# Short convolution in PSUM, score shift split from PSUM, and moved slab loads in an eight-core hybrid decoder layer

## Chip, cores and metric

The kernel runs on the 8 cores of one Trainium2 chip. Each core has TensorE (PE; its weight loads are PEld), VectorE (DVE), ScalarE (ACT), GpSimd (POOL) and SyncE (SP), which here issues almost all DMAs. The metric is the device time in microseconds of the slowest core; lower is better. No data pass between cores: each one projects keys and values for the whole sequence and then works on its own 256 tokens.

## What is computed

All is float32. The matrix products run as three fp32r products of high and low parts (hi·hi + hi·lo + lo·hi). Shapes: SEQ 2048, D_MODEL 1024, 8 heads of 64, 512 convolution channels, D_FF 2816.

```python
h = rmsnorm(x, g_mix); z = h @ w_in                 # gb, gc, xc, q, k, v, forget logit
y_conv = gb * causal_dwconv(gc * xc, w_conv)        # width 3, one weight per channel
F = cumsum(log_sigmoid(f_logit + b_f))
p = softmax(q.k / 8 + F[t] - F[s], causal); y_attn = p @ v
mix = concat(rmsnorm(y_conv, g_conv_out), rmsnorm(y_attn, g_attn_out))
x = x + mix @ w_o
u = causal_dwconv(rmsnorm(x, g_ffn) @ w_up, w_ffn_conv); a, g = u
out = rmsnorm(x + (silu(g) * a) @ w_down, g_final)
```

The normalisation of x is applied after the projection: a product in PSUM is multiplied by `rstd`, the inverse root mean square of each token.

## The kernel before

Three blocks follow each other, with a barrier of all engines between them.

**`project`** (0 to about 225 us) makes keys and values of all tokens, then the core's own 260 columns: four q tiles and the first `EARLY_CONV` = 5 of the 12 tiles of the convolution. The 12 are, for each of four groups of 128 channels i, the parts 0 (`c_gate`), 1 (`x_in`) and 2 (`b_gate`). Products go around six PSUM banks.

**`attend`** (about 225 to 370 us) makes the 7 other convolution tiles and then eight heads of attention. Its order is written out by slots: 64 slots, 8 per head, 2 key tiles in each, with 12 slots ahead of slot 0. In a slot PE does the first scores (L1068) of the group 12 slots ahead, whose running maximum DVE keeps in `run_max` (L1254, L1256), up to three pieces of a convolution tile (L84 to L86), the scores proper (L1087, L1088) and the weighted sums of the values (L1131 to L1133) of four slots before. ACT takes the exponentials `p_sb` and their high parts `p_hi`; the low parts `p_lo` are made on POOL (L1035) or DVE (L1287). After a head's last maximum PE turns it (L1054 is the causal bar's product, L1109 the turn of the shift), and DVE reduces it to `neg_max`, copies the high part into `shift` (L1273) and subtracts for the low part (L1275). DVE divides each pair of heads at the slots `DIVIDE_SLOTS` of a head (L1296, L1298).

**`mix_and_feed`** (370 to 603 us) is the output projection, the gated MLP and the last norm.

**Slabs.** All weights pass as slabs of 512 KB through one ring: SP loads `w_raw` (6 places), ACT makes `w_hi` (L194), POOL subtracts for `w_lo` (L201), PE uses them from 4 places. The load of a slab waits for the `w_lo` six slabs before; `w_hi` waits until PE has used the slab four before. `AHEAD` says how many of the core's own slabs are split inside `project`; the rest follow at the start of `attend`, and the last three at the slots `SLAB_SLOTS`. The slabs of the output projection are `in_w_o`.

**The convolution.** `Conv.scale` (L228) multiplies a tile in PSUM by `rstd` into SBUF, `Conv.convolve` makes `prod` = `c_gate`·`x_in` (L238), three taps into `conv_mixed` (L246, L248) and the product with `b_gate` into `y` (L252), all on DVE from and to SBUF.

**SP's queue in `attend`** is in program order: for head h the keys (`k_b`, `q_b`, `q_c`) of head h+1, then the wide keys (`k_a`, `q_a`) and the values (`v_h`) of head h. From head 2 on each waits until the head two (keys: three) before is used up.

## Time and profile before

| | us |
|---|---|
| three timed runs | 606.01 (median), 605.05 to 610.4 |
| the profiled execution | 604.63 |
| its span, slowest core (core 1) | 602.8 |
| spans of the 8 cores | 596.3 to 602.8 |
| busy on core 1: PE, PEld | 572.7 (95%), 545.5 (90%) |
| DVE, ACT, POOL | 363.2 (60%), 307.6 (51%), 275.0 (46%) |
| bytes moved by DMA | 104.22 MB |

Times are microseconds from the span's start on core 1 unless another core is named. A row of a timeline gives start, duration, engine, line, operation, out<-in by the program's names, shape, and in brackets the idle time of the engine before it and what ended that. `xN` means N instructions in a row. PEclk in the windows is the share of TensorE's clock that was granted; the two levels are 2.4 and 1.2 GHz.

### The profile page before, as it was taken

What the parts mean: (1) busy time and instruction counts of PE and PEld (TensorE: products, weight loads), DVE (VectorE), ACT (ScalarE), POOL (GpSimd) and SP (SyncE); (2) the same over time, 40 slices, a digit from 0 to 9 for tenths busy, and PEclk for the clock granted to TensorE, in tenths of its full rate; (3) what the DMA queues carried; (4) which work ended last, traced back from release to release, by engine and by line L of the source; (5) the groups of instructions that cost most, each with busy time, mean ns of one, the idle gap of its engine ahead of it and who ended that gap; (6) DMA issues with size and microseconds to landing.
All of it is one profiled execution on the core that took longest, in us unless ns stands there. A gap on an engine that the chain in (4) does not pass through costs nothing. (4 is left out here: it accounts for less than half of the span.)

```text
span 602.8 us, 10941 instructions; the slowest of 8 cores (596.3 to 602.8 us)
## 1 busy us (share of the span) xinstructions
PE 572.7 (95%) x4250; PEld 545.5 (90%) x4250; DVE 363.2 (60%) x589; ACT 307.6 (51%) x498; POOL 275.0 (46%) x169
## 2 busy tenths in 40 slices
PE   6999899999999987989999999998999999999995
PEld 5899799899998987988988988998999999999995
DVE  2565765565813655687798975676455545554553
ACT  5826145044132622168976787675545555555432
POOL 3841030030007877237564563776555655564402
PEclk9999999999999998899999999997999999999996
DMA  8576253533475798979889970884755545545001
GB/s 232 193 188 193 97 204 124 140 146 134 129 256 157 193 226 181 228 247 215 190 196 213 242 166 11 254 264 117 227 184 211 177 155 193 211 172 178 1 2 70
DMA packets 50443, 104.22 MB, mean 173 GB/s; under 512 B 5404, under 2 KB 25532, under 8 KB 50236
## 3 DMA queue, kind: packets, MB, share of 16 engines
q1 hardware_dynamic: 50104, 103.26, 59.0%
q8 instruction: 34, 0.56, 0.4%
q10 hardware_dynamic: 288, 0.27, 0.1%
q14 instruction: 17, 0.14, 0.1%
HBM read 84.32 MB, written 19.19 MB: 172 GB/s over the span
## 5 line engine op out<-in xcount | busy, mean ns | idle before, releaser
L201 POOL TENSOR_TENSOR w_lo<-w_raw,w_hi 128x1024 fp32r<-128x1024 f32 (+1 forms) x72 | 173.9, 2428 | 138.3 <-ACT w_hi L194 130.3
L194 ACT ACTIVATE w_hi<-w_raw 128x1024 fp32r<-128x1024 f32 (+1 forms) x72 | 75.4, 1058 | 59.3 <-PE psum L86 52.3
L84 PE MATMUL psum<-h_hi,w_hi 128*128 128x258 f32 x352 | 101.4, 288 | 2.8 <-DVE ff_lo L1764 2.8
L86 PE MATMUL psum<-h_hi,w_lo 128*128 128x258 f32 x352 | 100.8, 286 | 0.0
L85 PE MATMUL psum<-h_lo,w_hi 128*128 128x258 f32 x352 | 100.4, 285 | 0.0
L1035 POOL TENSOR_TENSOR p_lo<-p_sb,p_hi 128x516 fp32r<-128x516 f32 x37 | 49.6, 1345 | 52.0 <-ACT p_hi L1176 51.6
L84 PE MATMUL psum<-w_hi,x_hi 128*128 128x260 f32 x256 | 73.1, 285 | 0.0
L86 PE MATMUL psum<-w_hi,x_lo 128*128 128x260 f32 x256 | 72.3, 283 | 0.0
L85 PE MATMUL psum<-w_lo,x_hi 128*128 128x260 f32 x256 | 72.1, 282 | 0.0
L84 PEld LDWEIGHTS psum<-h_hi,w_hi 128*128 128x128 f32 x352 | 67.9, 193 | 3.0 <-issue 2.9
L85 PEld LDWEIGHTS psum<-h_lo,w_hi 128*128 128x128 f32 x352 | 68.1, 194 | 0.0
L86 PEld LDWEIGHTS psum<-h_hi,w_lo 128*128 128x128 f32 x352 | 67.9, 193 | 0.0
L481 POOL TENSOR_TENSOR k_lo<-k_f,k_hi 128x512 fp32r<-128x512 f32 (+1 forms) x20 | 24.7, 1239 | 88.0 <-ACT k_hi L596 87.9
L84 PE MATMUL psum<-x_hi,wk_hi 128*128 128x512 f32 x128 | 51.6, 403 | 3.2 <-DVE x_lo L667 3.2
L1170 ACT ACTIVATE p_sb<-psum 128x516 f32<-128x516 f32 x64 | 38.3, 598 | 30.6 <-PE psum L1088 27.0
L86 PE MATMUL psum<-x_hi,wk_lo 128*128 128x512 f32 x128 | 50.6, 395 | 0.0
L85 PE MATMUL psum<-x_lo,wk_hi 128*128 128x512 f32 x128 | 50.5, 394 | 0.0
L1576 PE MATMUL psum<-ff_lo,dn_hi 128*128 128x256 f32 x176 | 49.8, 283 | 0.0
L1578 PE MATMUL psum<-ff_hi,dn_lo 128*128 128x256 f32 x176 | 49.7, 282 | 0.0
L1574 PE MATMUL psum<-ff_hi,dn_hi 128*128 128x256 f32 x176 | 49.3, 280 | 0.0
L1754 DVE SCALAR_TENSOR_TENSOR u_sb<-psum,w_ffn_conv,u_sb 128x256 f32<-128x256 f32 x88 | 36.8, 477 | 20.3 <-ACT u_sb L1659 20.2
L84 PEld LDWEIGHTS psum<-w_hi,x_hi 128*128 128x128 f32 x256 | 48.2, 188 | 0.6 <-issue 0.2
(196 smaller groups left out, 1539.9 us busy)
## 6 DMA issues: line engine op xcount, KB each, us to landing
w_raw<-in_w_up SPq DMA_DIRECT2D x44, 512.0 KB, 6.4
dn_raw<-in_w_down SPq DMA_DIRECT2D x22, 512.0 KB, 5.0
v_d<-v_st SPq DMA_DIRECT2D x16, 512.0 KB, 2.7
w_raw<-in_w_own SPq DMA_DIRECT2D x16, 512.0 KB, 7.2
v_h<-v_d SPq DMA_DIRECT2D x8, 1024.0 KB, 9.9
x_raw<-in_x_chunks SPq DMA_DIRECT2D x15, 512.0 KB, 7.2
k_hi_d<-k_hi SPq DMA_DIRECT2D x16, 256.0 KB, 2.6
k_lo_d<-k_lo SPq DMA_DIRECT2D x16, 256.0 KB, 3.3
```

Source lines behind the costliest of these rows:

```text
L84: nc.tensor.matmul(out, l_hi, r_hi, start=start and n == 0, stop=False)
L85: nc.tensor.matmul(out, l_hi, r_lo, start=False, stop=False)
L86: last = nc.tensor.matmul(out, l_lo, r_hi, start=False, stop=stop and n == len(parts) - 1)
L194: self.nc.scalar.activation(hi, raw, ACT.Copy).then_inc(self.hi_ready, 1)
L201: self.nc.gpsimd.tensor_tensor(lo, raw, hi.bitcast(F32), ALU.subtract).then_inc(self.split, 1)
L481: g.tensor_tensor(k_lo[:, n % 2, cols], k_f[:, n % 2, cols], k_hi[:, n % 2, cols].bitcast(F32), ALU.subtract).then_inc(k_split, 1)
L1035: g.tensor_tensor(p_lo[:, n % SPLIT_RING, :, :], p_sb[:, n % P_RING, :, :], p_hi[:, n % SPLIT_RING, :, :].bitcast(F32), ALU.subtract).then ...
L1170: nc.scalar.activation(p_sb[:, n % P_RING, :, :], score_ps(n), ACT.Exp).then_inc(exp_done, 1)
L1574: nc.tensor.matmul(to, dn_hi[:, dn, cols], ff_hi[:, f % 2, :], start=f == 0 and c % 2 == 0, stop=False, skip_group_check=True)
L1576: nc.tensor.matmul(to, dn_hi[:, dn, cols], ff_lo[:, f % 2, :], start=False, stop=False, skip_group_check=True)
L1578: end = nc.tensor.matmul(to, dn_lo[:, dn, cols], ff_hi[:, f % 2, :], start=False, stop=last, skip_group_check=True)
L1754: v.scalar_tensor_tensor(u_sb[:, n % 4, :], psum[:, n % UP_BANKS, HALO - back:HALO - back + OWN], w_conv[:, 2 - back, F * half + f:F * hal ...
```

## The change

- **Convolution in PSUM.** A tile stays in its bank. Part 0 is multiplied by `rstd_sq` = rstd² into the one SBUF tile `c_gate`; part 1 is multiplied by `c_gate` in place, which makes the product; the three taps read that bank; part 2 is multiplied by `rstd` in place and `y` reads it. `x_in`, `b_gate` and `prod` are gone. The taps of a group start after part 1, not after part 2, and PE's reuse of a bank waits for the last reader (`released`). `rstd_sq` is computed once in `project`.
- **Shift from PSUM.** `neg_max` lies in bank 7, so the copy and the subtraction for `shift` read PSUM.
- **Memsets.** The four that prepare `q_b`, `q_c` and `shift` go from POOL to DVE, at the head of `attend`.
- **Slabs.** `AHEAD` falls by one: a slab is split in `attend` instead of `project`. The three late splits move from slots 7, 15, 23 to 31, 39, 47. The six loads of `in_w_o` that followed the loads of head 1 now follow the values of heads 2 (one), 3 (one), 4 (two) and 5 (two).
- **Order of loads.** The keys of head 2 come ahead of the values of head 0. `DIVIDE_SLOTS` goes from 0, 2, 4 to 2, 3, 4.

The diff, cut (the keyword arguments and declarations that go with it are left out):

```diff
+CONV_BANKS = (3, 4, 5, 3, 2, 4, 6)
-AHEAD = FIRST_CONV + EARLY_CONV + PLACES - 2
+AHEAD = FIRST_CONV + EARLY_CONV + 1
...
+    def bank(self, n):
+        return (KV_OUT + KT + n) % RING if n < EARLY_CONV else CONV_BANKS[n - EARLY_CONV]
+    def product(self, n):
+        return self.psum[:, self.bank(n), 0:W]
+    def scale(self, dve, n):
         i, part = n // 3, n % 3
-        if i >= 2:
-            dve.wait_ge(self.step, self.STEPS * (i - 1))
-        to = (self.c_gate, self.x_in, self.b_gate)[part]
-        lo = HALO if part == 2 else 0
-        self.nc.vector.tensor_tensor(to[:, i % 2, :], bank[:, lo:W], self.rstd[:, lo:W], ALU.mult).then_inc(self.scaled, 1)
-    def convolve(self, dve, i, steps=range(STEPS)):
+        v, bank = self.nc.vector, self.product(n)
+        if part == 0:
+            if i >= 1:
+                dve.wait_ge(self.scaled, 3 * i - 1)
+            v.tensor_tensor(self.c_gate[:, :], bank, self.rstd_sq[:, :], ALU.mult).then_inc(self.scaled, 1)
+        elif part == 1:
+            dve.wait_ge(self.scaled, 3 * i + 1)
+            v.tensor_tensor(bank, bank, self.c_gate[:, :], ALU.mult).then_inc(self.scaled, 1)
+        else:
+            gate = bank[:, HALO:W]
+            v.tensor_tensor(gate, gate, self.rstd[:, HALO:W], ALU.mult).then_inc(self.scaled, 1)
+    def convolve(self, dve, i, back):
         v, done = self.nc.vector, self.STEPS * i
-        for step in steps:
-            back = step - 1
-            if step == 0:
-                dve.wait_ge(self.scaled, 3 * i + 3)
-                if i >= 1:
-                    dve.wait_ge(self.step, done)
-                v.tensor_tensor(self.prod[:, :], self.c_gate[:, i % 2, :], self.x_in[:, i % 2, :],
-                                ALU.mult).then_inc(self.step, 1)
-            elif back < TAPS:
-                weight = self.w[:, TAPS - 1 - back, i:i + 1]
-                seen = self.prod[:, HALO - back:HALO - back + Q]
-                dve.wait_ge(self.step, done + step)
-                if back == 0:
-                    v.tensor_scalar(self.mixed[:, :], seen, weight, None, ALU.mult).then_inc(self.step, 1)
-                else:
-                    v.scalar_tensor_tensor(self.mixed[:, :], seen, weight, self.mixed[:, :], ALU.mult,
-                                           ALU.add).then_inc(self.step, 1)
+        dve.wait_ge(self.scaled, 3 * i + (3 if back == TAPS else 2))
+        if done + back > 0:
+            dve.wait_ge(self.step, done + back)
+        if back < TAPS:
+            weight = self.w[:, TAPS - 1 - back, i:i + 1]
+            seen = self.product(3 * i + 1)[:, HALO - back:HALO - back + Q]
+            if back == 0:
+                v.tensor_scalar(self.mixed[:, :], seen, weight, None, ALU.mult).then_inc(self.step, 1)
             else:
-                dve.wait_ge(self.step, done + step)
-                v.tensor_tensor(self.k["y"][:, i, :], self.b_gate[:, i % 2, :], self.mixed[:, :],
-                                ALU.mult).then_inc(self.step, 1)
+                v.scalar_tensor_tensor(self.mixed[:, :], seen, weight, self.mixed[:, :], ALU.mult,
+                                       ALU.add).then_inc(self.step, 1)
+        else:
+            v.tensor_tensor(self.k["y"][:, i, :], self.product(3 * i + 2)[:, HALO:W], self.mixed[:, :],
+                            ALU.mult).then_inc(self.step, 1)
+    def released(self, pe, n):
+        i, part = n // 3, n % 3
+        if part == 0:
+            pe.wait_ge(self.scaled, n + 1)
+        else:
+            pe.wait_ge(self.step, self.STEPS * i + (TAPS if part == 1 else TAPS + 1))
+    def last_in(self, bank, end):
+        return max(n for n in range(end) if self.bank(n) == bank)
...
                 if key == ("k", last, KT - 1):
+                    gate_lows()
                     dve.wait_ge(rstd_copied, 1)
-                    gate_lows()
+                    v.tensor_tensor(conv.rstd_sq[:, :], conv.rstd[:, :], conv.rstd[:, :],
+                                    ALU.mult).then_inc(rstd_copied, 1)
...
-    DIVIDE_SLOTS = (0, 2, 4)
+    DIVIDE_SLOTS = (2, 3, 4)
-    SLAB_SLOTS = (GROUPS - 1, 2 * GROUPS - 1, 3 * GROUPS - 1)
+    SLAB_SLOTS = (4 * GROUPS - 1, 5 * GROUPS - 1, 6 * GROUPS - 1)
+    RAW_O = {2: (0, 1), 3: (1, 2), 4: (2, 4), 5: (4, 6)}
...
-        neg_max = m.sb("neg_max", [P, SPREAD])
+        neg_max = psum[:, 7, SPREAD * P:SPREAD * P + SPREAD]
...
             sp.dma_start(g_out[:, :], a["g_out"]).then_inc(gain_loaded, DMA)
+            load_keys(2)
             load_values(0)
-            load_keys(2)
             load_wide(1)
             load_values(1)
-            for n in range(FIRST_O, FIRST_O + RAW):
-                slabs.load(sp, KV_SLABS + n)
             for h in range(2, HEADS):
...
                 load_wide(h)
                 load_values(h)
+                for n in range(*RAW_O.get(h, (0, 0))):
+                    slabs.load(sp, KV_SLABS + FIRST_O + n)
...
-            g.memset(q_b[SHIFT:ROWS, :, :].bitcast(F32), 1.0)
-            g.memset(q_c[SHIFT:ROWS, :, :].bitcast(F32), 1.0).then_inc(ones_set, 1)
-            pool.wait_ge(ones_set, 1)
-            g.memset(q_c[SHIFT:F_ROW, :, :].bitcast(F32), 0.0).then_inc(ones_set, 1)
-            pool.wait_ge(ones_set, 2)
-            g.memset(shift[:, :, :].bitcast(F32), 0.0).then_inc(shift_zeroed, 1)
...
-                    if CONV_BANKS[n] in CONV_BANKS[:n]:
-                        pe.wait_ge(conv.scaled, EARLY_CONV + CONV_BANKS.index(CONV_BANKS[n]) + 1)
+                    if n > CONV_ALONE and CONV_BANKS[n] != SUM_BANK:
+                        conv.released(pe, conv.last_in(CONV_BANKS[n], EARLY_CONV + n))
...
-                    pe.wait_ge(conv.scaled, EARLY_CONV + max(i + 1 for i, b in enumerate(CONV_BANKS) if
-                                                             b // PAIR == n + 1))
+                    for bank in range(PAIR * (1 + n), PAIR * (2 + n)):
+                        conv.released(pe, conv.last_in(bank, CONV_SLABS))
...
-                        pe.wait_ge(conv.scaled, CONV_SLABS)
+                        conv.released(pe, conv.last_in(SUM_BANK, CONV_SLABS))
...
-            taps = []
+            taps = [(EARLY_CONV // 3, back) for back in range(TAPS)]
             def convolve_some(steps):
                 for _ in range(min(len(taps), steps)):
-                    i, step = taps.pop(0)
-                    conv.convolve(dve, i, [step])
+                    conv.convolve(dve, *taps.pop(0))
             def mix_conv(n):
-                if (EARLY_CONV + n) % 3 == 0:
-                    convolve_some(len([i for i, _ in taps if i <= (EARLY_CONV + n) // 3 - 2]))
+                i, part = (EARLY_CONV + n) // 3, (EARLY_CONV + n) % 3
                 dve.wait_ge(slabs.conv_projected, n + 1)
-                conv.scale(dve, EARLY_CONV + n, conv_ps(n))
-                if (EARLY_CONV + n) % 3 == 2:
-                    taps.extend(((EARLY_CONV + n) // 3, step) for step in range(conv.STEPS))
+                conv.scale(dve, EARLY_CONV + n)
+                if part == 1:
+                    taps.extend((i, back) for back in range(TAPS))
+                elif part == 2:
+                    taps.append((i, TAPS))
...
+            v.memset(q_b[SHIFT:ROWS, :, :].bitcast(F32), 1.0)
+            v.memset(q_c[SHIFT:ROWS, :, :].bitcast(F32), 1.0).then_inc(ones_set, 1)
+            dve.wait_ge(ones_set, 1)
+            v.memset(q_c[SHIFT:F_ROW, :, :].bitcast(F32), 0.0).then_inc(ones_set, 1)
+            v.memset(shift[:, :, :].bitcast(F32), 0.0).then_inc(shift_zeroed, 1)
+            convolve_some(TAPS)
             for n in range(CONV_ALONE):
                 mix_conv(n)
+                convolve_some(1)
```

PE issues the same instructions in the same order. On DVE these rows stand at the end of `project`, from its third convolution tile on (before):

```order
L228 TENSOR_TENSOR b_gate<-psum,rstd_own 128x258
L238 TENSOR_TENSOR prod<-c_gate,x_in 128x260
L246 TENSOR_SCALAR conv_mixed<-prod,w_conv 128x258
L248 SCALAR_TENSOR_TENSOR conv_mixed<-prod,w_conv,conv_mixed 128x258 x2
L252 TENSOR_TENSOR y<-b_gate,conv_mixed 128x258
L228 TENSOR_TENSOR c_gate<-psum,rstd_own 128x260
L228 TENSOR_TENSOR x_in<-psum,rstd_own 128x260
L269 UNCONDITIONAL_BRANCH
```

and these at the same place after the change:

```order
L240 TENSOR_TENSOR psum<-psum,rstd_own 128x258
L252 TENSOR_SCALAR conv_mixed<-psum,w_conv 128x258
L254 SCALAR_TENSOR_TENSOR conv_mixed<-psum,w_conv,conv_mixed 128x258 x2
L257 TENSOR_TENSOR y<-psum,conv_mixed 128x258
L234 TENSOR_TENSOR c_gate<-psum,rstd_own_squared 128x260
L237 TENSOR_TENSOR psum<-psum,c_gate 128x260
L286 UNCONDITIONAL_BRANCH
```

The operation on `prod` is gone, and the taps and `y` have one input in PSUM. At the start of `attend` DVE has, before:

```order
L1227 UNCONDITIONAL_BRANCH
L228 TENSOR_TENSOR b_gate<-psum,rstd_own 128x258
L228 TENSOR_TENSOR c_gate<-psum,rstd_own 128x260
L1254 COPY run_max<-psum 128x516
L238 TENSOR_TENSOR prod<-c_gate,x_in 128x260
L246 TENSOR_SCALAR conv_mixed<-prod,w_conv 128x258
L1256 TENSOR_TENSOR run_max<-run_max,psum 128x516
L248 SCALAR_TENSOR_TENSOR conv_mixed<-prod,w_conv,conv_mixed 128x258 x2
```

and after:

```order
L1240 UNCONDITIONAL_BRANCH
L1314 MEMSET q_b 6x774
L1315 MEMSET q_c 6x774
L1317 MEMSET q_c 2x774
L1318 MEMSET shift 128x210
L252 TENSOR_SCALAR conv_mixed<-psum,w_conv 128x258
L254 SCALAR_TENSOR_TENSOR conv_mixed<-psum,w_conv,conv_mixed 128x258 x2
L240 TENSOR_TENSOR psum<-psum,rstd_own 128x258
L257 TENSOR_TENSOR y<-psum,conv_mixed 128x258
L234 TENSOR_TENSOR c_gate<-psum,rstd_own_squared 128x260
L1267 COPY run_max<-psum 128x516
```

The memsets are new here and the taps of the second group stand ahead of the first maximum, not between the first and the third. On SP's queue, after the values of head 1, before:

```order
L970 DMA v_h<-v_d 128x16x128
L175 DMA w_raw<-in_w_o 128x1024 x6
L954 DMA k_b<-k_hi_d 64x2x1024
L954 DMA k_b<-gate_rows 2x2048
L954 DMA q_c<-q_hi_d 64x258
```

and after, from the keys' small loads and wide loads of head 2 on to the keys of head 4:

```order
L983 DMA k_a<-k_hi_d 64x2x1024
L983 DMA k_a<-k_lo_d 64x2x1024
L989 DMA v_h<-v_d 128x16x128
L176 DMA w_raw<-in_w_o 128x1024
L973 DMA k_b<-k_hi_d 64x2x1024
L973 DMA k_b<-gate_rows 2x2048
L973 DMA q_c<-q_hi_d 64x258
```

The six slab loads have left the place behind head 1; one now stands between the values of head 2 and the keys of head 4.

## Rows read from the trace of the kernel before

**Rows 1.** Page: first line, two rows of the costliest groups

```profile
span 602.8 us, 10941 instructions; the slowest of 8 cores (596.3 to 602.8 us)
...
L194 ACT ACTIVATE w_hi<-w_raw 128x1024 fp32r<-128x1024 f32 (+1 forms) x72 | 75.4, 1058 | 59.3 <-PE psum L86 52.3
...
L1754 DVE SCALAR_TENSOR_TENSOR u_sb<-psum,w_ffn_conv,u_sb 128x256 f32<-128x256 f32 x88 | 36.8, 477 | 20.3 <-ACT u_sb L1659 20.2
```

**Rows 2.** Windows: us; busy of PE, PEld, DVE, ACT, POOL; PEclk; DMA share; GB/s

```profile
235.00:245.00 10.00, 7.38 (x38) 7.17 (x37) 6.89 (x10) 2.55 (x3) 5.86 (x4) 0.66 1.00 225
...
270.00:358.00 88.00, 82.68 (x665) 78.47 (x664) 72.39 (x115) 70.28 (x135) 53.52 (x42) 1.00 0.93 210
...
340.00:358.00 18.00, 16.91 (x140) 16.16 (x139) 13.40 (x24) 14.68 (x31) 12.68 (x12) 1.00 1.02 260
```

**Rows 3.** Timeline of DVE, end of project: start, duration, idle before

```profile
217.31 0.43 DVE L228 TENSOR_TENSOR b_gate<-psum,rstd_own 128x258 f32<-128x258 f32 x1 [2.42 <-PE psum L86]
...
218.50 2.38 DVE L246 TENSOR_SCALAR conv_mixed<-prod,w_conv 128x258 f32<-128x258 f32 x1
...
220.91 3.02 DVE L248 SCALAR_TENSOR_TENSOR conv_mixed<-prod,w_conv,conv_mixed 128x258 f32<-128x258 f32 x2
...
224.65 0.42 DVE L228 TENSOR_TENSOR x_in<-psum,rstd_own 128x260 f32<-128x260 f32 x1
```

**Rows 4.** Timeline of POOL, 215 to 240 us

```profile
215.77 7.35 POOL L201 TENSOR_TENSOR w_lo<-w_raw,w_hi 128x1024 fp32r<-128x1024 f32 x3 [0.20 <-ACT w_hi L194]
...
227.88 9.60 POOL L201 TENSOR_TENSOR w_lo<-w_raw,w_hi 128x1024 fp32r<-128x1024 f32 x4
```

**Rows 5.** Timeline of PE: start of attend, first scores (L1068)

```profile
225.40 0.36 PE L84 MATMUL psum<-wk_hi,w_hi 128*128 128x260 f32 x1 [2.43 <-PEq L269]
...
232.72 0.51 PE L1068 MATMUL psum<-q_c,k_b 70*128 70x258 f32 x2 [1.33 <-DMA q_b<-gate_rows]
...
238.29 0.80 PE L1068 MATMUL psum<-q_c,k_b 70*128 70x258 f32 x2 [2.62 <-DVE run_max L1256]
...
249.81 0.43 PE L1068 MATMUL psum<-q_c,k_b 70*128 70x258 f32 x2
...
255.86 0.51 PE L1068 MATMUL psum<-q_c,k_b 70*128 70x258 f32 x2
...
262.00 0.47 PE L1068 MATMUL psum<-q_c,k_b 70*128 70x258 f32 x2 [0.39 <-DVE run_max L1256]
...
265.09 0.51 PE L1068 MATMUL psum<-q_c,k_b 70*128 70x258 f32 x2 [1.06 <-DVE run_max L1254]
```

**Rows 6.** Timeline of DVE, two taps inside attend

```profile
235.30 2.33 DVE L246 TENSOR_SCALAR conv_mixed<-prod,w_conv 128x258 f32<-128x258 f32 x1
...
262.84 1.58 DVE L248 SCALAR_TENSOR_TENSOR conv_mixed<-prod,w_conv,conv_mixed 128x258 f32<-128x258 f32 x1
```

**Rows 7.** Waits of PE, 270 to 362 us: total, times, longest

```profile
PE psum L1109 <- DVE shift L1275: 2.1, 2, 1.3
...
PE psum L1068 <- DVE run_max L1256: 1.8, 3, 1.0
...
PE psum L1087 <- DMA k_a<-k_lo_d: 1.1, 1, 1.1
```

**Rows 8.** Timeline of SP's queue in attend

```profile
228.16 0.50 SPq L954 DMA_DIRECT2D q_c<-gate_rows  x1
...
248.43 8.98 SPq L175 DMA_DIRECT2D w_raw<-in_w_o  x6
```

**Rows 9.** w_raw loads, issued at 248.43; then at 256.50 and 256.98

```profile
DMA to landing us min/median/max: 12.7/12.7/12.7
...
DMA to landing us min/median/max: 10.4/10.8/11.2
```

**Rows 10.** DMA issues by form: count, KB each, median us to landing

```profile
k_a<-k_hi_d SPq DMA_DIRECT2D x8, 512.0 KB, 5.7
...
k_a<-k_lo_d SPq DMA_DIRECT2D x8, 512.0 KB, 7.6
```

More of the change, by code:

```diff
@@ L204, with __init__ @@
 class Conv:
-    def __init__(self, nc, m, k):
-        self.nc, self.k = nc, k
-        self.c_gate = m.sb("c_gate", [P, 2, W])
-        self.x_in = m.sb("x_in", [P, 2, W])
-        self.b_gate = m.sb("b_gate", [P, 2, Q])
-        self.prod = m.sb("prod", [P, W])
+    STEPS = TAPS + 1
+    def __init__(self, nc, m, k, psum):
+        self.nc, self.k, self.psum = nc, k, psum
+        self.c_gate = m.sb("c_gate", [P, W])
         self.mixed = m.sb("conv_mixed", [P, Q])
@@ L215, in __init__ @@
         self.rstd = m.sb("rstd_own", [P, W])
+        self.rstd_sq = m.sb("rstd_own_squared", [P, W])
         self.scaled = m.sem("conv_scaled")
         self.step = m.sem("conv_step")
[L219 to L228 removed]
@@ L771, in _ @@
                     dve.wait_ge(projected, n + 1)
-                    conv.scale(dve, key[1], ring_bank(n))
-                    if key[1] % 3 == 2 and key[1] + 1 < EARLY_CONV:
-                        conv.convolve(dve, key[1] // 3)
+                    if key[1] == 0:
+                        dve.wait_ge(rstd_copied, 2)
+                    conv.scale(dve, key[1])
+                    if key[1] % 3 == 2:
+                        for back in range(conv.STEPS):
+                            conv.convolve(dve, key[1] // 3, back)
                 else:
@@ L926, in score_ps @@
             return psum[:, PAIR * (1 + n % 2):PAIR * (2 + n % 2), 0:Q]
-        def conv_ps(n):
-            return psum[:, CONV_BANKS[n], 0:W]
         @block.sync
@@ L1042, in conv_piece @@
                     pe.wait_ge(slabs.split, KV_SLABS + first + n + 1)
-                    if CONV_BANKS[n] in CONV_BANKS[:n]:
-                        pe.wait_ge(conv.scaled, EARLY_CONV + CONV_BANKS.index(CONV_BANKS[n]) + 1)
+                    if n > CONV_ALONE and CONV_BANKS[n] != SUM_BANK:
+                        conv.released(pe, conv.last_in(CONV_BANKS[n], EARLY_CONV + n))
                 (hi, lo), (x_hi, x_lo) = slabs.place(first + n), slabs.own_x()
-                end = split_product(nc, conv_ps(n), [(hi[:, c, :], lo[:, c, :], x_hi[:, c, :], x_lo[:, c, :])], c == 0,
+                end = split_product(nc, conv.product(EARLY_CONV + n), [(hi[:, c, :], lo[:, c, :], x_hi[:, c, :], x_lo[:, c, :])], c == 0,
                                     c == C - 1)
@@ L1805, in build @@
         slabs = Slabs(nc, m, a)
-        conv = Conv(nc, m, k)
+        conv = Conv(nc, m, k, psum)
         project(nc, k, a, d, psum, slabs, conv)
```

3 lines of the change are left out of this document (removed).

## The prediction

> **What bounds the kernel now.** I read the page first: the slowest core takes 602.8 us and TensorE (PE) is busy 95% of it [rows 1]; the profiled execution took 604.63 us, 1.8 more than the span, and the three timed runs have a median of 606.01. With PE at 95% the only time to be had is where PE stands still or runs at a lower clock. The table of windows shows both in one place: from 235 to 245 us PE was granted 0.66 of its clock, so most of that stretch ran at 1.2 instead of 2.4 GHz, while 270 to 358 us has full clock, 82.7 us of work in 88 and a DMA share of 0.93 [rows 2]. So I looked at the engines around 215 to 270 us and at the queue behind it.
>
> At the end of `project` VectorE (DVE) has the convolution of the first channel tile. A product from PSUM takes 0.43 us, but the tap from `prod` takes 2.38 us and the next two 3.02 us [rows 3]. GpSimd (POOL) runs subtractions of 2.45 us one after another, from 215.77 to 223.12 [rows 4], and the slow taps end when a POOL instruction ends: 215.77 plus two is 220.67, and the first tap is over at 220.88. A tap with one input in PSUM (L1754) takes 0.48 us on average, 88 times, although POOL is busy beside it [rows 1]. DVE ends at 225.07; PE, idle for 2.43 us, starts `attend` at 225.40 [rows 3, 5]. Ten us later it repeats: the tap at 235.30 takes 2.33 us, until POOL's four subtractions end at 237.48, and PE waits 2.62 us for the running maximum queued behind it [rows 4, 5, 6].
>
> **The lock.** The Trainium skill, page SBUF — State Buffer, section "SBUF: two separate sides", calls the pair of ports between DVE and GpSimd an exclusive lock, held for the whole instruction, which a DVE instruction with two SBUF inputs or in a two-port mode needs. This trace agrees, by the two ends just named.
>
> **The change, part by part.**
>
> *End of project.* PE had finished at 225.40 − 2.43 = 222.97. The three taps now read PSUM and are done before the last two tiles arrive, so DVE has one operation of 0.43 us left after PE: 223.40, plus the 0.33 us that the barrier took before (225.07 to 225.40) gives 223.73 to 223.8. Gain 1.6 us. One slab leaves this block, so POOL ends 2.4 us earlier, at 220.7, and does not bound it. The new square of `rstd` has two SBUF inputs and can be locked out for one subtraction, 2.4 us; it lies in the q products, six PSUM banks ahead of PE. I cost it at nothing; were the cover gone it would be up to 2.4.
>
> The Trainium skill, page VectorE: DVE Perf Modes, section on the TRN2 errata, speaks against PSUM sources: its table charges 62 cycles more than for SBUF, by its figures an estimated 1.0 us of DVE time over 16 instructions. The rows show 0.43 and 0.48 us for PSUM operands; by the page DVE would be busier, by the rows not, and either hides in slots where DVE waits for PE.
>
> *Start of attend.* PE's second tile now needs a slab that was split in `project` before. It needs 1.06 us on ScalarE [rows 1] and 2.4 on POOL, so it is ready 3.6 us after the block starts and PE wants it at about 2.9: a wait of 0.7. That is covered, because the first score waits for head 0's keys: it started 7.32 us after the block in the trace, of which 1.33 were idle [rows 5]. The four memsets go from POOL to DVE. SyncE (SP) issues the load that waits for them at 228.16, 2.8 us in [rows 8]. A DVE memset isn't in the trace. Three times 0.43 us (260 elements) bounds one of 774 elements at 1.3, three of them at 3.9, that is 1.1 us late; the lower bound is no delay. I take none, since a memset reads nothing and needs no fixed latency for reading; 0 to 1.1 goes to the range. Zero, then, for the stretch up to the first score.
>
> *First scores.* The first score starts at 232.72, the ninth at 249.81: 17.1 us for eight slots. The next four take 6.05 us (to 255.86), 1.5 each [rows 5]. Taps from PSUM of 0.5 us fit beside the 0.7 us maximum, so I give the eight slots 12.2 us: gain 4.9. It includes the wait of 2.62 and the low clock, worth 10 × (1 − 0.66) = 3.4 [rows 2]; the two overlap.
>
> *Head 0.* A last tap, 1.58 us instead of 0.5, delays the maximum: 262.00 to 265.09 is 3.1 us for a slot of 1.5 [rows 5, 6]. The taps are now finished before. Gain 1.4.
>
> *Heads 1 to 7.* PE waits 2.1 us for the shift's split, twice, 1.8 us for maxima and 1.1 us for `k_a` [rows 7]. The shift now comes from PSUM: −2.1. The three slabs' subtractions move from heads 0 to 2 to heads 3 to 5 and the divisions away from them: the 1.8 stays, as other locks of the same kind do.
>
> *The slabs' loads.* This part speaks against the change. In the trace six slabs of 512 KB were asked for in one burst, from 248.43 to 257.4 [rows 8]. The first landed at 248.43 + 12.7 = 261.1, the last at 256.98 + 11.2 = 268.2 [rows 9]: 1.4 us each. They now stand inside heads 2 to 5, each right in front of the next head's keys. There the share is 0.93; the fullest stretch shows 1.02 [rows 2], so 88 × (1.02 − 0.93) = 7.9 us are free. Six slabs bring 8.4 us: +0.5 over the old length, and then the queue and not PE sets the pace, so the 2.1 us of the shift are lost. The bounds are −2.1 (all hidden) and, with slabs at 2.6 us, 15.6 − 7.9 = +7.7; 2.6 is what `k_a` of the same size shows (7.6 − 5.7 plus the 0.6 us between their issues) [rows 10]. I take +0.5, by the rows of the slabs themselves. "In order of use" only swaps loads that land many us before they are needed: 0.
>
> **Sum.** −1.6 − 4.9 − 1.4 + 0.5 = −7.4. Against the profiled 604.6 that is 597.2, against the median 606.0 it is **598.6 us**.
>
> **Rivals.**
> - *All loads hidden.* The heads keep −2.1: −10.0, 596.0. For it: the burst's slabs took only 1.4 us each and the sum misses by half a microsecond; against: 8.4 us is more than 7.9, and every gap would have to be filled.
> - *Queue at the full price.* A slab costs `k_a`'s 2.6 us: −7.9 + 7.7 = −0.2, 605.8. Every head's keys come late, PE waits at the first score of heads 4 to 7. Half of that price gives about 602.
> - *The low clock stays.* The idle time before the first scores is still 0.8 + 0.7 + 0.75 us, and PE may be granted 1.2 GHz for half as long as before: +1.7, 600.3. For it: the clock fell here before; against: it fell in the trace after 2.43, 1.33 and 2.62 us of idling.
> - *Memsets locked out.* If POOL's first subtraction gets in between, the third memset waits 2.4 us and head 0's keys with it: −7.4 + 2.4 = −5.0, 601.0. Against it: an instruction without an input should not need POOL's read port.
> - *Slower.* The free 7.9 us can't be used, because each slab is asked for when the values already fill the queue and the free time lies elsewhere; at 2.6 us each, +15.6 − 7.9 = +7.7, 613.7. It is slower than before from 1.3 us per slab on if nothing is free, so the room decides; that the share falls to 0.93 on average between the heads' bursts speaks against it.
> - *The change doesn't do what it says.* If PSUM operands were locked as well, only the loads would count; the 0.48 us of L1754 excludes that.
>
> **How the numbers follow.** Forecast (597 to 600.2) 0.50; all hidden 0.12; queue at half to full price 0.16; low clock stays 0.12; memsets 0.05; slower 0.05, of which 0.04 by over 1%. To leave no more than 0.2 outside, the range goes from the hidden case less the spread of runs, 595, to within the full price, 604.5. A change of about 1% is what a measurement of this kernel can tell from none. Below 599.95 lie the forecast but for its upper edge (0.47) and the hidden case (0.12): faster 0.59. Slower 0.04, the rest, 0.37, within 1%.
>
> **What would show it.** Right: `attend` starts about 1.6 us earlier; no DVE tap over 0.7 us; nine first scores within 12.5 us; no PE wait for the shift over 0.3 us. Queue: PE waits on keys or `k_a` of 0.5 to 2.5 us in heads 3 to 7, with a DMA share near 1 from head 2 to head 7. Wrong: DVE memsets over 1.3 us, or the ninth first score no earlier than 247; or, for the loads, heads 2 to 7 as much as 2 us shorter or over 4 us longer.

## The result and the profile after

The kernel became slower by about 1%: 613.2 us (median of 20 executions) against 605.5 (median of 20 of the kernel before), a ratio of 1.0093 with a 95% interval of 1.0071 to 1.0114. The forecast was 598.6, between 595 and 604.5. In some executions, whatever the kernel, the cores of one die or both run at a lower granted clock and the time is longer, 7 of these 20 and 1 of the 20 before; the ratios and the means over executions leave them out, and so left the two medians are 612.6 and 605.3.

The profiled execution took 608.43 us, the shortest of its 20; its cores span 599.9 to 606.7. All rows below are of core 1 where no other core is named, as before. Over 13 executions of the changed kernel the mean of the eight cores is 604.6 us and the slowest core 610.2; 17 of the kernel before, taken on another occasion (that of ctl below), have 601.4 and 606.0. The kernel before took about 2 us longer on that occasion than beside the changed kernel (means of 607.9 and 606.0), so these two differences, 3.2 and 4.2, are likely too small; the ratio stands for 5.6 us.

The first two lines of the page, of core 4:

```profile
span 606.7 us, 10954 instructions; the slowest of 8 cores (599.9 to 606.7 us)
...
PE 575.2 (95%) x4250; PEld 546.7 (90%) x4250; DVE 353.9 (58%) x590; ACT 308.2 (51%) x498; POOL 272.9 (45%) x165
```

The windows that answer to [rows 2], with 320 to 330 us added (columns as there):

```profile
235.00:245.00 10.00, 8.96 (x59) 8.75 (x60) 5.18 (x9) 2.55 (x3) 6.17 (x4) 0.83 1.02 200
270.00:358.00 88.00, 78.98 (x612) 75.72 (x611) 62.63 (x106) 64.51 (x121) 48.17 (x37) 0.94 0.99 226
320.00:330.00 10.00, 5.91 (x30) 5.87 (x31) 2.54 (x4) 4.02 (x8) 1.27 (x1) 0.66 1.04 208
```

The start of `attend` is better: PE works 9.0 instead of 7.4 us of the first window, at a higher granted clock. In the heads it is the other way round: 79.0 us of work where there were 82.7, the DMA share up from 0.93 to 0.99, and a stretch at 0.66 of the clock that was not there. The third window in the kernel before:

```profile
320.00:330.00 10.00, 8.73 (x74) 8.40 (x73) 8.82 (x14) 7.11 (x14) 5.14 (x4) 1.00 1.04 238
```

PE's waits from 270 to 362 us, to be held against [rows 7] (the wait for head 7's `k_a`, 1.4 us, ends just behind the window, at 362.7):

```profile
PE psum L1081 <- DMA q_b<-gate_rows: 6.4, 3, 4.2
PE psum L1081 <- DVE run_max L1269: 2.2, 3, 0.9
PE psum L1081 <- DVE run_max L1267: 0.4, 1, 0.4
```

The wait for the shift is gone, as meant. In its place stand three waits for a head's keys, 6.4 us; all eight cores have such waits, between slots 32 and 56 of the table below. The timeline of PE (L1081 are the first scores):

```profile
225.45 0.36 PE L84 MATMUL psum<-wk_hi,w_hi 128*128 128x260 f32 x1 [0.81 <-PEq L286]
...
229.07 0.39 PE L84 MATMUL psum<-wk_hi,w_hi 128*128 128x260 f32 x1 [0.51 <-POOL w_lo L202]
...
235.48 0.51 PE L1081 MATMUL psum<-q_c,k_b 70*128 70x258 f32 x2 [3.26 <-DMA q_b<-gate_rows]
...
256.06 0.51 PE L1081 MATMUL psum<-q_c,k_b 70*128 70x258 f32 x2 [1.08 <-DVE run_max L1269]
...
290.38 0.50 PE L1081 MATMUL psum<-q_c,k_b 70*128 70x258 f32 x2 [1.57 <-DMA q_b<-gate_rows]
...
324.09 0.80 PE L1081 MATMUL psum<-q_c,k_b 70*128 70x258 f32 x2 [4.15 <-DMA q_b<-gate_rows]
```

The barrier costs 0.81 us instead of 2.43 [rows 5], the missing slab 0.51. At 324.09 PE comes from 4.15 us of idling, and the window from 320 to 330 shows what follows: until 329 us its matmuls of 258 columns take 0.42 us and start 0.21 us apart, instead of 0.28 and 0.12. The DVE rows say why the start got faster (compare [rows 3]): every tap takes about 0.5 us, and a memset of 774 elements 0.70. It holds on every core: in the first profile of the kernel before 39 of the 128 operations on `prod` and `conv_mixed` of the eight cores took over 0.7 us, up to 2.68; of the 96 taps of the changed kernel none took over 0.49, and POOL was at work beside 70 of them.

```profile
219.27 0.48 DVE L252 TENSOR_SCALAR conv_mixed<-psum,w_conv 128x258 f32<-128x258 f32 x1
219.86 1.09 DVE L254 SCALAR_TENSOR_TENSOR conv_mixed<-psum,w_conv,conv_mixed 128x258 f32<-128x258 f32 x2
...
225.63 0.70 DVE L1314 MEMSET q_b<- 6x774 f32 x1 [0.51 <-PEq L286]
```

SyncE's queue around the keys of head 6, first in the changed kernel, then in the kernel before:

```profile
304.67 0.39 SPq L989 DMA_DIRECT2D v_h<-v_d  x1
305.10 6.63 SPq L176 DMA_DIRECT2D w_raw<-in_w_o  x2
311.90 0.58 SPq L973 DMA_DIRECT2D k_b<-k_hi_d  x1
```

```profile
306.99 0.39 SPq L970 DMA_DIRECT2D v_h<-v_d  x1
313.57 0.57 SPq L954 DMA_DIRECT2D k_b<-k_hi_d  x1
```

The issue of a slab behind 1 MB of values holds SyncE for 6.2 us (the second for 0.4). That looks like the reason why the keys were late, but it isn't: they had to wait for their place in any case. SyncE's waits say so, for 311 to 312.2 us of the changed kernel and for 306 to 314.5 of the kernel before:

```profile
SPq L973 <- PE psum L1067: 0.2, 1, 0.2
```

```profile
SPq L954 <- PE psum L1054: 6.2, 1, 6.2
```

In both kernels the keys are asked for as soon as PE is done with the head three before, and so it is on the eight cores of the changed kernel in 36 of 40 cases. What differs is what stands in the queue ahead of them. The first of the slabs lands 11.4 us after its issue began, at 316.5, the second 9.0 after its own, at 320.3; PE's wait for the keys, behind both, ends at 324.0. The Trainium skill, page DMA: Bandwidth & Descriptors, section "Queues, rings and completion order", says that each DMA engine consumes the descriptors of a ring in ring order; the trace agrees, since these landings follow the order of the issues.

One table for all runs: the mean over the eight cores of each profiled execution, in us, worked out from PE's rows. A slot is the time from one pair of first scores to the next; slot 0 here is the first of the 64, so slot 24 begins with the first scores of head 3 (in the kernel's own count, as in `SLAB_SLOTS`, that is slot 12). Single profiles of one kernel differ by 1 us and more in a column.

| | project | barrier | to first score | slots 0-8 | 8-16 | 16-24 | 24-40 | 40-56 | 56 to end of attend | mix_and_feed |
|---|---|---|---|---|---|---|---|---|---|---|
| before | 222.1 | 2.2 | 7.4 | 15.5 | 12.2 | 15.7 | 32.0 | 27.8 | 33.8 | 231.0 |
| before, second profile | 223.2 | 2.8 | 7.6 | 15.6 | 12.2 | 16.8 | 32.9 | 28.2 | 34.0 | 230.8 |
| changed | 224.1 | 0.8 | 7.8 | 12.3 | 13.2 | 13.0 | 30.8 | 33.8 | 37.5 | 229.8 |
| burst | 225.1 | 1.6 | 8.1 | 12.5 | 13.4 | 16.4 | 29.2 | 29.0 | 37.7 | 230.9 |
| pad | 222.1 | 0.9 | 8.2 | 12.3 | 13.3 | 13.4 | 30.2 | 33.5 | 38.5 | 230.8 |
| burst_pad | 223.1 | 1.5 | 9.5 | 12.7 | 13.3 | 16.2 | 28.5 | 28.3 | 37.3 | 230.8 |
| spread | 222.8 | 2.6 | 7.7 | 15.2 | 12.2 | 14.4 | 30.1 | 34.4 | 37.0 | 231.7 |
| thin_pad | 222.8 | 1.3 | 9.2 | 13.1 | 13.3 | 13.0 | 27.8 | 28.2 | 38.5 | 231.2 |
| tail_pad | 223.1 | 1.6 | 8.9 | 12.8 | 13.3 | 13.0 | 27.4 | 28.2 | 35.0 | 230.4 |
| before_tail | 222.8 | 2.7 | 7.8 | 15.2 | 12.2 | 15.3 | 32.5 | 28.1 | 33.6 | 230.2 |
| before_64 | 223.6 | 2.7 | 7.5 | 15.5 | 12.3 | 15.5 | 30.6 | 28.0 | 33.9 | 229.5 |
| best | 222.4 | 1.0 | 8.7 | 11.7 | 12.6 | 13.3 | 27.5 | 28.2 | 35.0 | 230.5 |
| thin_own | 223.3 | 0.8 | 7.0 | 11.9 | 13.3 | 13.2 | 27.6 | 28.1 | 35.2 | 230.8 |
| order | 223.7 | 0.8 | 6.8 | 11.3 | 12.6 | 19.0 | 29.6 | 28.1 | 34.9 | 230.7 |

### The profile page after: what moved, and what is told of

Read it like the earlier page. It is cut to its first block and busy times, and to the rows that moved or that the text cites. A ratio compares the mean times of both kernels' runs of the same rounds, so it can differ in the third digit from the quotient of the medians.

```text
span 606.7 us, 10954 instructions; the slowest of 8 cores (599.9 to 606.7 us)
## 1 busy us (share of the span) xinstructions
PE 575.2 (95%) x4250; PEld 546.7 (90%) x4250; DVE 353.9 (58%) x590; ACT 308.2 (51%) x498; POOL 272.9 (45%) x165
## 5 line engine op out<-in xcount | busy, mean ns | idle before, releaser
L85 PE MATMUL psum<-h_lo,w_hi 128*128 128x258 f32 x352 | 100.1, 284 | 0.0
L86 PE MATMUL psum<-h_hi,w_lo 128*128 128x258 f32 x352 | 99.7, 283 | 0.0
L86 PE MATMUL psum<-w_hi,x_lo 128*128 128x260 f32 x256 | 72.4, 283 | 0.0
L85 PE MATMUL psum<-w_lo,x_hi 128*128 128x260 f32 x256 | 72.2, 282 | 0.0
L85 PEld LDWEIGHTS psum<-h_lo,w_hi 128*128 128x128 f32 x352 | 67.5, 192 | 0.0
L86 PEld LDWEIGHTS psum<-h_hi,w_lo 128*128 128x128 f32 x352 | 67.1, 191 | 0.0
L1183 ACT ACTIVATE p_sb<-psum 128x516 f32<-128x516 f32 x64 | 38.3, 599 | 38.7 <-PE psum L1101 33.6
L1269 DVE TENSOR_TENSOR run_max<-run_max,psum 128x516 f32<-128x516 f32 x56 | 38.6, 689 | 22.7 <-PE psum L1081 16.4
L85 PE MATMUL psum<-x_lo,wk_hi 128*128 128x512 f32 x128 | 51.5, 403 | 0.0
L86 PE MATMUL psum<-x_hi,wk_lo 128*128 128x512 f32 x128 | 51.5, 402 | 0.0
## 6 DMA issues: line engine op xcount, KB each, us to landing
v_h<-v_d SPq DMA_DIRECT2D x8, 1024.0 KB, 11.4
```

The source lines that it names most:

```text
L85: nc.tensor.matmul(out, l_hi, r_lo, start=False, stop=False)
L86: last = nc.tensor.matmul(out, l_lo, r_hi, start=False, stop=stop and n == len(parts) - 1)
L1183: nc.scalar.activation(p_sb[:, n % P_RING, :, :], score_ps(n), ACT.Exp).then_inc(exp_done, 1)
L1269: v.tensor_tensor(run_max[:, :, :], run_max[:, :, :], first_ps, ALU.max).then_inc(maxed, 1)
```

## The experiments

Two things had to be explained: the late keys, and that `project` became 1 to 2 us longer although PE's work in it was not edited.

**ctl: the kernel before, profiled again.**

> The kernel before, unchanged, for a second profile. It tells what of the difference between the two traces belongs to the kernels. In the first trace of the kernel before, the third and fourth group of 96 key products in project take 22.4 and 22.0 us on every core; after the change 23.0 and 22.5, though no instruction of these groups was edited. Theory placement (the changed list of tiles moved everything in SBUF that is allocated behind the convolution's tiles): 22.4 and 22.0 again. Rival, it differs from execution to execution: anything up to 23.0 and 22.5. From slot 16 to the end of attend 107 to 115 us, mean near 109.

The third and fourth group of key products took 22.4 or 22.5 and 22.0 us on all eight cores, from first to last start, as in the first profile. In the changed kernel it was 22.9 or 23.0 and 22.5 on every core. The difference belongs to the kernel. The heads from slot 16 on took 111.9 us on average, 2.6 more than in the first profile of the same code; single profiles differ by that much. 1.1 of it lies in slots 16 to 24, from a wait for head 3's keys at slot 24, which the kernel before has on some cores: 0.9 and 2.1 us on two cores of the first profile, 3.3 to 4.5 us on three of this one. The longest, on core 7:

```profile
280.37 0.80 PE L1068 MATMUL psum<-q_c,k_b 70*128 70x258 f32 x2 [4.54 <-DMA q_b<-gate_rows]
```

**burst: the slabs' loads back in one burst.**

```diff
             load_values(1)
+            for n in range(FIRST_O, FIRST_O + RAW):
+                slabs.load(sp, KV_SLABS + n)
...
-                for n in range(*RAW_O.get(h, (0, 0))):
-                    slabs.load(sp, KV_SLABS + FIRST_O + n)
```

> The changed kernel with the six loads of in_w_o back in one burst behind the values of head 1; all else stays. Theory queue (each slab in front of the next head's keys makes these late by 2.5 us, and PE stands still and then runs at 1.2 GHz for some us): the stretch from slot 16 to the end of attend falls from a mean of 115.2 us to about 106, no wait for keys over 1 us is left in heads 3 to 7, the time is about 604 us or 0.997 of before. Rival, the waits come from the new order of the other loads or from the later splits on POOL: it stays above 112, and the time at 1.007 or more.

610.05 us, ratio 1.0049 (1.0026 to 1.0073), halfway. Slots 40 to 56 fell from 33.8 to 29.0 us as the queue theory has it, but slots 16 to 24 rose from 13.0 to 16.4. The row of core 3 shows where: head 3's keys, asked for behind the burst.

```profile
277.72 0.80 PE L1081 MATMUL psum<-q_c,k_b 70*128 70x258 f32 x2 [4.59 <-DMA q_b<-gate_rows]
```

The kernel before has this wait on 5 of 16 cores (ctl); here, where PE needs 3 us less for the slots in front of it, 6 of 8 have it, 0.8 to 4.6 us. Cores 4 and 5 of this profile were granted only 0.941 of the clock; without them the two stretches are 28.7 and 16.9 us, which changes nothing. The rival (load order, later splits) is out for slots 40 to 56, and the expected 106 us from slot 16 on was not reached (112.3): the queue has no room for six slabs in that place either.

**pad: the addresses of before.** All tiles of `project` that are allocated behind the convolution's lie 1296 words per partition lower after the change.

```diff
         self.rstd_sq = m.sb("rstd_own_squared", [P, W])
+        self.spare = m.sb("spare", [P, 1296])
```

> The changed kernel with one unused tile of 1296 words per partition behind rstd_sq, so that every later tile of project stands at the address that it has in the kernel before. Theory placement: the third and fourth group of key products take 22.4 and 22.0 us instead of 23.0 and 22.5, project ends about 2 us earlier, the time is 2 us less than that of the changed kernel (ratio to before 1.006). Rival (more work beside PE, or the execution): no change, 1.009.

The groups took 22.4 or 22.5 and 22.0 us again on every core, and `project` ended at 222.1 instead of 224.1. It has no ratio of its own; what the addresses are worth in time is read from the next run.

**burst_pad: both edits.**

> Both of the edits before together. Queue and placement: 602 us, 0.994 of before, with project as short as before, the start of attend 3 us shorter and slots 16 to the end 3 us shorter. If only the queue theory holds: 0.997. If neither holds: 1.007 to 1.009.

607.71 us, ratio 0.9992 (0.9965 to 1.0019), against 1.0049 for burst on the same chip: the addresses alone are worth 0.57%, with about 0.35 either way, and the mean of the cores over nine executions each fell from 603.6 to 601.0 us. The traces show 1.0 us of it directly, in the two groups; where the rest lies they don't show. The time is above the 602 expected, since the wait at slot 24 is still there: slots 16 to 24 took 16.2.

Groups by line, 105 to 126 us, of the third group: the kernel before, the changed one, and burst_pad. Columns: busy us, mean ns | idle.

```profile
L86 PE MATMUL psum<-x_hi,wk_lo 128*128 128x512 f32 x30 | 11.7, 389 | 0.0
L85 PE MATMUL psum<-x_lo,wk_hi 128*128 128x512 f32 x30 | 11.7, 389 | 0.0
```

```profile
L85 PE MATMUL psum<-x_lo,wk_hi 128*128 128x512 f32 x29 | 11.5, 396 | 0.0
L86 PE MATMUL psum<-x_hi,wk_lo 128*128 128x512 f32 x29 | 11.4, 395 | 0.0
```

```profile
L85 PE MATMUL psum<-x_lo,wk_hi 128*128 128x512 f32 x29 | 11.3, 389 | 0.0
L86 PE MATMUL psum<-x_hi,wk_lo 128*128 128x512 f32 x28 | 10.9, 389 | 0.0
```

Six or seven nanoseconds on these products of 512 columns, and 5.3 from the start of one to the start of the next over the whole group; between the changed kernel and pad only the place of the tiles in SBUF differs.

**spread: the loads' move alone, in the kernel before** (with the three later splits that it needs).

```diff
-            for n in range(FIRST_O, FIRST_O + RAW):
-                slabs.load(sp, KV_SLABS + n)
...
+                for n in range(*RAW_O.get(h, (0, 0))):
+                    slabs.load(sp, KV_SLABS + FIRST_O + n)
...
-    SLAB_SLOTS = (GROUPS - 1, 2 * GROUPS - 1, 3 * GROUPS - 1)
+    SLAB_SLOTS = (4 * GROUPS - 1, 5 * GROUPS - 1, 6 * GROUPS - 1)
+    RAW_O = {2: (0, 1), 3: (1, 2), 4: (2, 4), 5: (4, 6)}
```

> The kernel before with one part of the change alone: the six loads of in_w_o stand behind the values of heads 2, 3, 4 and 5, and the three splits that need them at slots 31, 39 and 47. Theory queue: the keys of heads 4 to 7 come late, slots 32 to 56 take 48 to 50 us instead of 43 to 48, and the time is 4 to 8 us longer than before, ratio 1.008 to 1.012. Rival (the slabs are hidden where PE is slower anyway, with DVE's taps and the split shift as in the kernel before): 1.000.

613.26 us, ratio 1.0115 (1.0088 to 1.0142). Slots 40 to 56 took 34.4 us against 27.8 and 28.2. The waits from 270 to 362 us:

```profile
PE psum L1069 <- DMA q_b<-gate_rows: 5.0, 2, 3.3
PE psum L1069 <- DVE run_max L1257: 2.8, 4, 1.0
PE psum L1110 <- DVE shift L1276: 1.6, 2, 0.8
```

This part alone costs as much as the whole change; the two intervals overlap.

**thin_pad: the slabs with an eighth of their bytes**, on top of pad.

```diff
+        if FIRST_O <= s - KV_SLABS < FIRST_O + RAW:
+            raw, src = raw[:, 0:1, :], src[:, 0:1, :]
         sp.dma_start(raw, src).then_inc(self.loaded[s % RAW], DMA)
```

> The changed kernel with the addresses of before, in which each of the six loads of in_w_o brings one eighth of its bytes (so the output projection is computed from wrong weights; all instructions stay). Theory queue: the loads' bytes are what makes the keys late, not where they stand in SyncE's program: no wait for keys over 0.5 us in heads 3 to 7, from slot 16 to the end of attend 104 to 106 us, time 598 to 600 us, 0.987 of before. Rival (SyncE's order or its issue time costs, or the high rate of other loads is enough): above 110 us and 605 or more.

602.63 us, ratio 0.9927 (0.9894 to 0.9960). From slot 16 to the end of `attend` it took 107.5 us where pad took 115.5: 8.0 us for seven eighths of six slabs, 1.5 us per slab. So the bytes count, at a price close to the 1.4 of the forecast. The rival is out: these loads stand in the same place and still hold SyncE for 5.0 to 6.2 us on core 1, but no core waits longer than 1.4 us for the keys of heads 4 to 7 (core 1 no longer than the 0.5 expected), where in the changed kernel the longest such wait was 2.7 to 4.2 us, by core. But 107.5 is not the 104 to 106 expected; the row of the waits from 270 to 362 us shows the rest:

```profile
PE psum L1103 <- DMA k_a<-k_lo_d: 2.6, 1, 2.6
```

This is head 7's `k_a`, behind three full slabs that both kernels ask for just in front of it.

**tail_pad: the loads where the queue is free**, on top of pad.

```diff
             load_values(1)
+            for n in range(FIRST_O, FIRST_O + 4):
+                slabs.load(sp, KV_SLABS + n)
             for h in range(2, HEADS):
-                if h == HEADS - 1:
-                    for n in own_slabs[-len(SLAB_SLOTS):]:
-                        slabs.load(sp, KV_SLABS + n + RAW)
...
-                for n in range(*RAW_O.get(h, (0, 0))):
-                    slabs.load(sp, KV_SLABS + FIRST_O + n)
+            for n in range(FIRST_O + 4, FIRST_O + RAW + len(SLAB_SLOTS)):
+                slabs.load(sp, KV_SLABS + n)
```

> The changed kernel with the addresses of before, and the slabs' loads where the queue is free in the trace: four right behind the values of head 1 (the DMA share was 0.48 from 260 to 280 us in the changed kernel), and two, with the three that stood in front of head 7's wide keys, behind the values of head 7. Theory queue: no wait for the keys of head 3 (four slabs at 1.3 us are through before SyncE asks for them), none over 1 us for heads 4 to 7 nor for k_a of head 7, from slot 16 to the end 105 us, time 599 to 601 us, 0.99 of before. Rivals: the two late slabs make mix_and_feed wait, its 229 to 231 us become 233 or more; or four slabs are still too many for the hole and slots 16 to 24 take 15 us or more.

600.24 us, ratio 0.9888 (0.9851 to 0.9925), as expected. Slot 16 to the end took 103.7 us on average and 103.6 to 104.7 on the single cores: no wait for a key is left in that stretch of core 1. `mix_and_feed` stayed at 230.4. The window from 270 to 358 us, columns as in [rows 2]:

```profile
270.00:358.00 88.00, 84.62 (x687) 81.03 (x685) 70.27 (x117) 73.83 (x142) 56.05 (x43) 1.00 0.93 215
```

Against the changed kernel PE does 5.6 us more in the same 88. The places are read from two rows, the first of the changed kernel, the second of the kernel before:

```profile
260.00:280.00 20.00, 19.32 (x160) 18.43 (x158) 14.38 (x25) 15.71 (x32) 10.58 (x9) 1.00 0.48 100
```

```profile
360.00:380.00 20.00, 19.27 (x154) 18.49 (x153) 12.75 (x15) 12.66 (x24) 7.98 (x6) 1.00 0.20 57
```

**before_tail: the same places in the kernel before.** The edit is that of tail_pad.

> The kernel before with the loads' new places alone: four slabs of in_w_o behind the values of head 1, two more and the three that stood in front of head 7's wide keys behind the values of head 7. Convolution, shift and memsets as before. Theory: PE, not the queue, bounds the heads here, so it gains only the wait for k_a (0.5 us on average) and part of the keys' waits: ratio 0.995 to 1.000. Then the convolution in PSUM and the shift from PSUM are worth what is left of 0.989, 4 to 7 us, once the queue has room. Rival (the edits on DVE are worth little, the loads all): 0.990.

605.8 us, ratio 0.9956 (0.9932 to 0.9979). So with the queue free, all other edits together are worth 0.9888 against 0.9956, some 4 us. The mean of the cores is 594.0 against 600.1 us, but on different chips: the kernel before took 600.7 on the one and 601.8 on the other, which leaves 5.0 us. PE's waits from 225 to 362 us keep the old pattern:

```profile
PE psum L1067 <- DVE run_max L1255: 7.0, 5, 3.7
PE psum L84 <- PEq L269: 3.4, 1, 3.4
PE psum L1108 <- DVE shift L1274: 2.1, 2, 1.2
```

**before_64: other addresses in the kernel before.**

```diff
         self.rstd = m.sb("rstd_own", [P, W])
+        self.spare = m.sb("spare", [P, 16])
```

> The kernel before with one unused tile of 16 words (64 bytes) per partition behind rstd_own, nothing else. The changed list of tiles moves the later tiles by 5184 bytes, which is 40 times 128 plus 64. Theory placement at a granularity of 128 bytes: the third and fourth group of 96 key products take 23.0 and 22.5 us instead of 22.4 and 22.0, as in the changed kernel, and the time is 2 us longer, ratio 1.003. Rival (distance between tiles or a coarser granularity counts): 22.4 and 22.0.

Neither: 22.7 or 22.8 and 22.2 or 22.3 us on all cores, and in the third group

```profile
L85 PE MATMUL psum<-x_lo,wk_hi 128*128 128x512 f32 x29 | 11.4, 392 | 0.0
L86 PE MATMUL psum<-x_hi,wk_lo 128*128 128x512 f32 x29 | 11.3, 391 | 0.0
```

64 bytes move the duration, but by half as much as 5184 bytes do, so it is no simple matter of 128-byte steps. The time was 0.9989 (0.9959 to 1.0020) of before: 0.6 us in two groups are below what this measurement can tell. Which tile's address it is stays open.

**best: no tap beside the shift.** tail_pad, with

```diff
-                convolve_some(2 if slot < 0 else 1)
+                convolve_some(0 if slot < 0 and g == MAX_TURN + 1 else 2 if slot < 0 else 1)
```

> The kernel with addresses of before and slabs in the queue's free places, and in slots ahead of slot 0 no tap in the slot in which DVE makes the shift. Theory: DVE's order there (reduction, two small operations, the product in PSUM, two taps, then the maximum) is what PE waits 1.07 us for at the twelfth first score; slots 8 to 16 take 12.2 us instead of 13.3, the time is 599 us, 0.987. Rival (the tap is late somewhere else): no difference to 0.989.

597.86 us, ratio 0.9825 (0.9779 to 0.9871), better than both kernels. Slots 8 to 16 took 12.6 us, not 12.2, and the wait of 1.07 at slot 12, which every core of the changed kernel has, is gone. The rows of DVE there: the maximum now follows the product in PSUM at once.

```profile
248.59 0.56 DVE L1282 TENSOR_REDUCE psum<-psum 86x3 f32<-86x384 f32 x1
...
249.46 0.44 DVE L238 TENSOR_TENSOR psum<-psum,c_gate 128x260 f32<-128x260 f32 x1
249.80 0.68 DVE L1269 TENSOR_TENSOR run_max<-run_max,psum 128x516 f32<-128x516 f32 x1
```

The intervals of best and tail_pad overlap and they ran on different occasions, so that the edit makes the kernel faster as a whole is not shown; the 0.7 us at slots 8 to 16 is what the traces show of it.

**thin_own: fewer bytes in front of head 0's keys.** tail_pad, with an eighth of the bytes of the last three slabs of `in_w_own`:

```diff
+        if FIRST_O - 3 <= s - KV_SLABS < FIRST_O:
+            raw, src = raw[:, 0:1, :], src[:, 0:1, :]
```

> The same without that last edit, and the last three loads of in_w_own, which are under way when attend starts, bring one eighth of their bytes (three tiles of the convolution are computed from wrong weights). Theory: head 0's keys land behind these slabs in the queue, so the first score starts within 8 us of PE's last product in project on all cores instead of 9 to 12, and the time is 1 to 2 us shorter than with all bytes. Rival (the keys take 6 us from issue to landing by themselves): the first score stays at 9.5 us behind that product or later.

The first score came 7.4 to 8.2 us behind PE's last product in `project` (mean 7.8) instead of 9.2 to 12.2 (mean 10.5). The time was 596.84 us, ratio 0.9811 (0.9769 to 0.9853). The keys of head 0 wait for the slabs in front of them.

**order: two slabs behind head 0's keys.** best, with all bytes and

```diff
-            for n in range(RAW + 2 * KT, FIRST_O):
-                slabs.load(sp, KV_SLABS + n)
...
             load_keys(0)
+            for n in range(RAW + 2 * KT, FIRST_O):
+                slabs.load(sp, KV_SLABS + n)
             load_keys(1)
```

> The best kernel so far (addresses of before, slabs in the free places, no tap beside the shift) with the last two loads of in_w_own asked for behind head 0's keys instead of in front of them; all bytes stay. Theory: with the bytes of three such slabs out of the way the first score came 7.8 us behind PE's last product in project, with them 9.8 to 10.5; with two moved it comes at 8.0 to 8.8 and the time is 1 to 1.5 us less: 0.980 to 0.981 of before. Rivals: the 1 MB only shifts the wait to head 1's keys or head 0's wide keys (slots 0 to 16 get longer by as much), or the stages' last stores are what head 0's keys wait for: 0.9825 again.

The first half held: the first score at 7.4 to 7.9 us, mean 7.6, better than forecast. The time did not: 603.23 us (602.3 over the four executions that the ratio rests on), ratio 0.9888 (0.9845 to 0.9931), more than best by 0.6%, with intervals that overlap. The trace shows that what was won at slot 0 was lost with interest at slot 24:

```profile
276.84 0.80 PE L1081 MATMUL psum<-q_c,k_b 70*128 70x258 f32 x2 [6.12 <-DMA q_b<-gate_rows]
```

The 1 MB now stands ahead of everything from head 1's keys on (on core 1 the last of the burst's four slabs lands at 272.7 us instead of 267.1 in best) and PE is 2 us earlier, so the four slabs no longer fit in front of head 3's keys, and slots 16 to 24 take 19.0 us instead of 13.3. The rival was right about the mechanism, only the wait shifted further than to head 1.

## Why the prediction was wrong

By its own steps, with the two profiles of before averaged where the table is used:

- **End of project, −1.6.** The barrier's idle time fell by 1.7 us (2.5 to 0.8). But PE's own time there grew by 1.5 us (222.65 to 224.1), which the forecast did not have; 1.0 of it are the addresses (ctl, pad), the rest is no more than single profiles differ by. And the first score does not follow the barrier but the keys: in the seven traces with the new DVE code and all slabs in front of the keys it came 8.6 to 10.9 us (means of the cores, 9.9 over all) behind PE's last product, in the five of the old code 9.6 to 10.4 (10.2). The slab loads in front of head 0's keys decide it, so most of the term was never on the path.
- **Memsets, 0.** Right: 0.70 us each, within the bound of 1.3. The slab split in `attend` costs 0.51, forecast 0.7.
- **First scores, −4.9.** The mechanism is right, all taps are at 0.5 us. The forecast end, 12.2, was right (12.3); the start was taken from core 1, the worst of eight with 17.1 us, and the mean of the cores was 15.5 or 15.6, so −3.3.
- **Slots 8 to 16, nothing forecast.** +1.0: in one slot DVE makes the shift, the product in PSUM and two taps ahead of a maximum (best).
- **Head 0, −1.4.** By its own rows this is 3.1 − 1.5 = 1.6. Slots 16 to 24 fell by 3.2 us: 2.3 on every core, of which 1.7 are waits for maxima, and 0.9 on average because no core waits at slot 24 for head 3's keys any more.
- **Heads 1 to 7, +0.5. This is the step that failed.** From slot 24 to the end of `attend` the changed kernel took 102.1 us, the kernel before 93.6 and 95.1: +7.8. The shift's 2.1 us did go. The later splits exchange waits for maxima of 0.9 to 3.7 us at slot 38 or 39 for one of 0.9 to 1.0 at slot 62 or 63 (spread has the same). The price of a slab, 1.4 us, was about right (1.5 by thin_pad); the 2.6 us of the upper bound is 2.5 by its own rows. What was wrong is the 7.9 us of free room. They were computed from the mean share of 88 us, but a slab can only use what is free at its own place in the order. Right in front of each next head's keys the slabs cost PE about their full price, 8.0 us for seven eighths of six; where the queue had room (share 0.48 at 260 to 280 us, with the burst gone, and 0.20 at 360 to 380) they cost nothing that the traces show (tail_pad). This is the rival that was called "Slower", with a chance of 0.05: slower than before from 1.3 us per slab on if nothing is free. With 1.5 us and nothing free that is what happened: 9.1 us for six slabs, more than the 6.9 that came in elsewhere (1.7 at the barrier, 3.3 + 3.2 in the slots to 24, less 1.0 and 0.3).
- **What made it worse.** The longest stall was followed by a stretch at the lower clock (0.66 in the window at 320), and the mean granted clock over the executions was 0.979 against 0.981, by an estimate 1.6 us of 604. And the gain works against itself: with the queue free PE needs 13.9 us for eight slots between 24 and 56 (tail_pad) instead of 15.0 or 15.3, so the queue has less time for each head's 2.8 MB; burst and order show the same at slot 24.
- **The lock.** Right: no tap with one input in PSUM was held up. The forecast for the edits outside the loads was −7.9 with the shift's 2.1 on top, 10.0; before_tail against tail_pad shows 4 to 5 us with the queue free.
- **PSUM as a source.** The table of the Trainium skill, page VectorE: DVE Perf Modes, section on the TRN2 errata, spoke for slower taps from PSUM. The trace agrees for TENSOR_SCALAR, 0.48 us on 24 of the 32 taps where the free ones from SBUF took 0.35 to 0.36; SCALAR_TENSOR_TENSOR took at most 0.49 us from PSUM and, when free, 0.47 to 0.49 from SBUF. So there is a small price on one of three taps, and it was hidden.

The sum from the table: +1.5 −1.7 +0.3 −3.3 +1.0 −3.2 +7.8 −1.1 (`mix_and_feed`, not explained) = +1.3 us for the mean of the cores in these profiles, of which that of the changed kernel is its shortest execution. The 5.6 us of the ratio are larger; the profiles don't show where the rest lies.

## What to carry to other kernels

A transfer that moves is paid at its new place: read the queue's share in the few microseconds between the neighbours it will stand between, not over the whole stage, and ask what is issued right behind it and when that is needed. A faster engine shortens the time that the queue has, so a burst that was hidden before may no longer be. And an edit that changes the sizes of tiles moves all tiles behind them; profile untouched code too, since it can change, here by 2.2% in two groups of products.
